# Norms as products with a diagonal of inverse roots, modulation as columns, an unsplit last feed-forward step and identity warm-ups

## What was changed

The pre-norm's rows are no longer scaled and shifted by VectorE. The turning of X becomes a product with a diagonal matrix of the inverse roots, and scale and shift are applied per partition (as columns) when the turned banks are read. In the pool stage the inverse roots are multiplied into the window bands, and the shift enters through a table of band sums, a new input. Three of the six pairs go, two products that turn the modulation rows to columns come. The last of the six feed-forward steps is made in full precision over all 160 columns at once. The warm-up products at the start change from a one-hot table in the fast format (24) to the identity in full precision (12).

```diff
-PAIRS = [... six ...]
+PAIRS = [(row_of(0, 1), row_of(0, 2)), (row_of(1, 1), POOL_ROW), (None, row_of(1, 2))]
-            keep_warm(WIN, 2 * PAUSE, bank[bank_of(("pos", 6, 0))])
+            warm_up(ident, PAUSE, bank[bank_of(("pos", 6, 0))])
...
             chunk_columns(0)
-            keep_warm(P, 2 * PAUSE, bank[bank_of(("pos", 6, 0))])
+            warm_up(ident, PAUSE, bank[bank_of(("pos", 6, 0))])
...
                     spread_pair(0)
-                    spread_pair(1)
+                    spread_columns(0)
...
+            def spread_columns(group):
+                out = claim(pe, ("columns", group))
+                pe.wait_ge(rows_ready, group + 1)
+                for q in range(4):
+                    last = pe.matmul(out[:, q * P:(q + 1) * P], rows[:, q * P:(q + 1) * P], ident, start=True, stop=True)
+                last.then_inc(ready, 1)
...
 def turn(layer, parts):
-                        last = pe.transpose(out[:, c * P:(c + 1) * P], hn[:, c0:c0 + P], ident)
+                        last = pe.matmul(out[:, c * P:(c + 1) * P], X[:, c0:c0 + P], diag[:, i // 2, :], start=True, stop=True)
...
 def ffn(layer, stage, held):                                        # TensorE
-                for s in range(NSTEP):
+                for s in range(LAST):
                     ...
+                            if s == 0 and kind == "gate" and k % 2 == 0:
+                                pe.wait_ge(turned_lo, 4 * layer + k // 2 + 1)
                     ...
+                n = P * seg_tiles(LAST)
+                for kind in ("gate", "up"):
+                    w = weights(pe, (kind, layer, LAST))
+                    out = claim(pe, (kind, layer, LAST))
+                    for t in range(seg_tiles(LAST)):
+                        for k in range(KT):
+                            last = pe.matmul(out[:, t * WIN:(t + 1) * WIN], w[:, k * n + t * P:k * n + (t + 1) * P], hT_all[:, k, :],
+                                             start=k == 0, stop=k == KT - 1)
+                    last.then_inc(ready, 1)
+                    if kind == "gate":
+                        turn_hidden(layer, LAST - 1)
...
+            def pre_rows(which):                                     # VectorE
+                with_eps(x_squared, 3 * PRES.index(which) + 1)
+                inverse_rows(2 * PRES.index(which) + 1)
+                if which == "pool":
+                    for i in range(2):
+                        v = slice(2 * i, 2 * i + 2)
+                        dve.tensor_scalar(bands[:, 0, v, :], bands[:, 0, v, :], inv[:, 0:1], None, ALU.mult).then_inc(inverse_placed, 1)
+                else:
+                    dve.tensor_scalar(diag[:, 0, :], ident, inv[:, 0:1], None, ALU.mult).then_inc(inverse_placed, 1)
+            def pool_sums(scale):
+                for k in range(KT):
+                    src = take(dve, ("pooled", k // 3))
+                    ins = dve.scalar_tensor_tensor(out=pooledT[:, k, :], in0=src[:, k % 3 * WIN:(k % 3 + 1) * WIN], scalar=mod_cols[:, scale, k:k + 1],
+                                                   in1=pooledT[:, k, :], op0=ALU.mult, op1=ALU.add)
+            def turned_rows(layer, scale, shift):
+                def whole(i):
+                    src = take(dve, ("turn", layer, i // 2))
+                    for k in (2 * i, 2 * i + 1):
+                        ins = dve.tensor_scalar(hT_all[:, k, 0:P], src[:, k % 4 * P:(k % 4 + 1) * P], mod_cols[:, scale, k:k + 1],
+                                                mod_cols[:, shift, k:k + 1], ALU.mult, ALU.add)
+                def low(i):
+                    v = slice(2 * i, 2 * i + 2)
+                    dve.wait_ge(turned_hi, 4 * layer + i + 1)
+                    dve.tensor_tensor(hT_lo[:, v, :], hT_all[:, v, 0:P], hT_hi[:, v, :].bitcast(F32), ALU.subtract).then_inc(turned_lo, 1)
+                whole(0)
+                for i in range(1, 4):
+                    whole(i)
+                    low(i - 1)
+                low(3)
...
             ffn(0, "wout", G1_0, A2_0, SH2_0, True)                  # VectorE
+            scale_pool()
             post_rows("down0", G2_0)
-            pre_rows("pool", A1_1, SH1_1)
+            pool_shift(SH1_1)
+            pre_rows("pool")
             post_left("down0", G2_0)
-            pre_left("pool", A1_1, SH1_1)
+            pre_left("pool")
             spread_done()
-            scale_pool()
+            pool_sums(A1_1)
...
+            pool.dma_start(band_sums[:, :, :], a["band_sums"]).then_inc(bands_landed, 16)   # after the branch product
             pool.wait_ge(window_added, 1)
             pool.dma_start(bands[:, :, :, :], a["bands"]).then_inc(bands_landed, 16)
```

More of the change, by code:

```diff
@@ L133, in units_in_order @@
         elif x[0] == "branch":
-            mixer += [("branch", i) for i in range(3)] + pair_units(0) + pair_units(1)
+            mixer += [("branch", i) for i in range(3)] + pair_units(0) + [("columns", 0)]
         elif x == ("mod", *GROUPS[0][-1], 3):
@@ L155, in units_in_order @@
             + y("wout") + halves(0) + ffn(0, "wout")
-            + y("down0") + [("post", "down0"), ("pre", "pool")] + [("pooled", i) for i in range(3)] + pair_units(4)
+            + y("down0") + [("post", "down0"), ("pre", "pool")] + [("pooled", i) for i in range(3)]
             + y("pool") + halves(1) + ffn(1, "pool")
@@ L170, in last_reads @@
     at = {x: i for i, x in enumerate(steps)}
-    last = {"rec": lambda x: ("rec", x[1], 1), "branch": lambda x: ("branch",), "gate": lambda x: ("up",) + x[1:]}
+    last = {"rec": lambda x: ("rec", x[1], 1), "branch": lambda x: ("branch",), "gate": lambda x: x if x[2] == LAST else ("up",) + x[1:]}
     return [at[last[x[0]](x) if x[0] in last else x] for x in ITEMS]
@@ L195, in banks @@
     for u in UNITS:
-        if u[0] in ("mods", "cmod", "stat") or u[0] == "pair" and u[1] > 1 and u[2] == 4:
+        if u[0] in ("mods", "cmod", "stat") or u[0] == "pair" and u[1] > 0 and u[2] == 4:
             b = 7
@@ L246, in splits_in_order @@
     for layer in range(2):
-        out += [(kind, layer, s, i) for s in range(NSTEP) for kind in ("gate", "up") for i in range(4)]
+        out += [(kind, layer, s, i) for s in range(LAST) for kind in ("gate", "up") for i in range(4)]
         out += [("down", layer, i // 4, i % 4) for i in range(FT)]
@@ L738, in ffn @@
             def ffn(layer, stage, held):
-                for i in range(2):
-                    taken(pe, ("turn", layer, i))
-                for s in range(NSTEP):
+                for s in range(LAST):
                     tiles = seg_tiles(s)
@@ L785, in pooled @@
                               start=k % 3 == 0, stop=False, skip_group_check=True)
                 left_sum("pre", "pool")
[L787 to L790, removed]
-                                     start=False, stop=k % 3 == 2 or k == KT - 1, skip_group_check=True)
-                    if k % 3 == 2 or k == KT - 1:
-                        last.then_inc(ready, 1)
@@ L802, in pool_product @@
                     pe.matmul(out[g // 2][:, g % 2 * LB:(g % 2 + 1) * LB], chosen(g // 2, POOL_ROW), rows[q, g % 2 * LB:(g % 2 + 1) * LB],
[L803 to L810, removed]
+                              start=g % 2 == 0, stop=False, skip_group_check=True)
                 for g in range(4):
@@ L814, in pool_product @@
                               rows[:, g % 2 * LB:(g % 2 + 1) * LB], start=True, stop=False)
+                pe.wait_ge(inverse_placed, 5)
+                for k in range(KT):
+                    e = D + k % 2 * P
+                    last = pe.matmul(sums[k // 3][:, k % 3 * WIN:(k % 3 + 1) * WIN], X[:, e:e + P], bands[:, 1, k // 2, :],
+                                     start=False, stop=k % 3 == 2 or k == KT - 1, skip_group_check=True)
+                    if k % 3 == 2 or k == KT - 1:
+                        last.then_inc(ready, 1)
+                w = weights(pe, ("pool",))
+                pe.wait_ge(pool_scaled, 1)
+                for g in range(4):
+                    taken(pe, ("pooled", (2 * g + 1) // 3))
+                    for e in range(2):
+                        last = pe.matmul(out[g // 2][:, g % 2 * LB:(g % 2 + 1) * LB], pooledT[:, 2 * g + e, 0:P],
+                                         w[:, (2 * g + e) * LB:(2 * g + e + 1) * LB], start=False, stop=g % 2 == 1 and e == 1, skip_group_check=True)
+                    if g % 2:
+                        last.then_inc(ready, 1)
                 for e in range(2):
@@ L906, in copy_pair @@
                 for half in range(2):
-                    if PAIRS[n][half] is not None and n not in DIRECT:
+                    if PAIRS[n][half] is not None:
                         for i in range(2):
@@ L1051, in turned_rows @@
             def turned_rows(layer):
[L1052 to L1063, removed]
+                for i in range(4):
+                    if i % 2:
+                        taken(act, ("turn", layer, i // 2))
+                    else:
```

(101 more changed lines are left out.)

190 lines of the change are left out of this document (75 added, 115 removed).

## What the kernel has to compute

```python
def rms_norm(x, g):
    return x * lax.rsqrt(jnp.mean(x * x, axis=-1, keepdims=True) + EPS) * g

def layer_forward(x, cond, p, h0):
    sh1, sc1, g1, sh2, sc2, g2 = modulation(cond, p['mod_w'], p['mod_b'])   # silu(cond) @ w + b, six parts
    h = rms_norm(x, p['mix_pre_g']) * (1.0 + sc1) + sh1
    y = rglru_mixer(h, ...) or pool_mixer(h, ...)
    x = x + g1 * rms_norm(y, p['mix_post_g'])
    h = rms_norm(x, p['ffn_pre_g']) * (1.0 + sc2) + sh2
    return x + g2 * rms_norm(swiglu(h, p['ffn_w_in'], p['ffn_w_out']), p['ffn_post_g'])

def swiglu(h, w_in, w_out):
    gate, up = jnp.split(h @ w_in, 2, axis=-1)
    return (jax.nn.silu(gate) * up) @ w_out

def pool_mixer(h, pool_w, pool_b, pool_scale):
    # per group of 256 channels: window mean of 2, 4, 8 or 16 tokens minus the token
    pooled = stack([centred_window_mean(groups[:, :, gi], win) - groups[:, :, gi] ...])
    return (einsum('btgc,gcd->btgd', pooled, pool_w) + pool_b) * pool_scale
```

## Where the time went without the edit

| | |
|---|---|
| timed runs | 607.83 us median |
| profiled execution | 608.27 us; span of its slowest core 606.5 us |
| busy: TensorE, VectorE, ScalarE | 95%, 67%, 52% |
| chain that ended last | PE 83%, DMA 6%, DVE 5%, ACT 3% |
| gate products of the mixer, full precision, 146 columns | L645 x512, 68.1 us (two passes to a product) |
| identity warm-ups after the pool product | L490 x24, 2.94 us |
| first and second modulation chunk | L535, 3.62 and 3.57 us; the third 1.88 us |
| split gate and up products of a last step | 5.8 us of TensorE |
| mean granted clock of the cores | 0.965 to 0.980 |

### Its profile

The page is one execution under the profiler, slowest core; times in us unless marked ns, Lnnn a source line. Parts: engine busy times, 40 slices in busy tenths (PEclk is TensorE's granted clock), DMA queues, the critical chain, the costliest instruction groups (busy, mean ns, idle before and its releaser), DMA issues.

```text
span 606.5 us, 11729 instructions; the slowest of 8 cores (597.4 to 606.5 us)
## 1 busy us (share of the span) xinstructions
PE 576.0 (95%) x4990; PEld 455.9 (75%) x4990; DVE 408.6 (67%) x599; ACT 316.6 (52%) x504; POOL 14.6 (2%) x32
## 2 busy tenths in 40 slices
PE   5789999999999998998979999999988999999997
PEld 5379877787898795893458778896765887889675
DVE  3956763435975984959667676676767776765864
ACT  3721411366068068492446667565646767655653
POOL 1150000000000000000000000000000000000000
PEclk8957999999999998998979999999999999999999
DMA  8999749999999499999886865589559178656911
GB/s 233 318 331 337 261 151 307 347 314 349 306 337 359 169 299 335 336 342 313 308 255 231 283 236 179 209 288 349 197 162 358 38 278 278 210 209 214 353 60 44
DMA packets 49076, 158.92 MB, mean 262 GB/s; under 512 B 1764, under 2 KB 11364, under 8 KB 42304
## 3 DMA queue, kind: packets, MB, share of 16 engines
q1 hardware_dynamic: 48320, 155.85, 76.3%
q0 software_dynamic: 560, 2.08, 1.0%
q10 hardware_dynamic: 144, 0.24, 0.1%
HBM read 157.50 MB, written 0.66 MB: 261 GB/s over the span
## 4 chain that ended last, share of the span: by engine, by line
PE 83%; DMA 6%; DVE 5%; ACT 3%; issue 1%; SPq 1%; DVEq 0%
PE bank L586 15%; PE bank L588 15%; PE bank L587 15%; PE bank L645 9%; PE bank L766 7%; PE bank L554 4%; DMA ring<-in_l_ffn_w_in 4%; PE bank L657 3%; PE bank L629 3%; DMA h<-in_x_slots 3%; PE bank L601 2%; PE bank L535 2%; PE bank L495 2%; PE bank L732 1%; PE bank L581 1%
## 5 line engine op out<-in xcount | busy, mean ns | idle before, releaser
L1450 DVE TENSOR_TENSOR w_lo<-ring,w_hi 128x1024 fp32r<-128x1024 f32 (+1 forms) x112 | 128.4, 1166 | 45.3 <-ACT w_hi L1014 44.2
L1014 ACT ACTIVATE w_hi<-ring 128x1024 fp32r<-128x1024 f32 (+1 forms) x112 | 111.4, 1014 | 48.4 <-PE bank L588 32.7
L586 PE MATMUL bank<-w_hi,hT_hi 128*128 128x512 f32 (+1 forms) x192 | 74.5, 388 | 2.9 <-DVE hT_lo L1456 2.9
L588 PE MATMUL bank<-w_lo,hT_hi 128*128 128x512 f32 (+1 forms) x192 | 73.1, 381 | 0.0
L587 PE MATMUL bank<-w_hi,hT_lo 128*128 128x512 f32 (+1 forms) x192 | 73.0, 380 | 0.0
L645 PEld LDWEIGHTS bank<-u,ring 128*128 128x128 f32 x512 | 66.9, 193 | 6.1 <-DMA ring<-in_gate_w 2.9
L645 PE MATMUL bank<-u,ring 128*128 128x146 f32 (+1 forms) x512 | 68.1, 295 | 2.4 <-DMA ring<-in_gate_w 2.0
L586 PE MATMUL bank<-h_hi,ring_split 128*128 128x350 f32 x168 | 59.0, 351 | 0.9 <-DVE h_lo L1321 0.9
L587 PE MATMUL bank<-h_hi,ring_split 128*128 128x350 f32 x168 | 54.4, 324 | 0.0
L588 PE MATMUL bank<-h_lo,ring_split 128*128 128x350 f32 x168 | 54.3, 323 | 0.0
L948 ACT ACTIVATE rec<-bank 128x350 f32<-128x350 f32 x24 | 10.2, 461 | 74.8 <-DVE u L1247 50.4
(11 more groups left out here) (178 smaller groups left out, 890.0 us busy)
## 6 DMA issues: line engine op xcount, KB each, us to landing
ring<-in_l_mod_w SPq DMA_DIRECT2D x20, 2048.0 KB, 17.3
ring<-in_l_ffn_w_in SPq DMA_DIRECT2D x16, 2048.0 KB, 14.4
ring<-in_gate_w SPq DMA_DIRECT2D x8, 2048.0 KB, 14.9
ring<-in_l_ffn_w_out SPq DMA_DIRECT2D x8, 2048.0 KB, 11.9
ring<-in_first_mod_w SPq DMA_DIRECT2D x4, 2048.0 KB, 26.4
extra<-in_l_ffn_w_in SPq DMA_DIRECT2D x4, 2048.0 KB, 9.4
h<-in_x_slots SPq DMA_DIRECT2D x8, 525.0 KB, 13.6
ring<-in_l_w_in SPq DMA_DIRECT2D x4, 1024.0 KB, 14.8
```

What stands on the lines that cost most here:

```text
L586: pe.matmul(out, x_hi, hi, start=first, stop=False)
L588: return pe.matmul(out, x_hi, lo, start=False, stop=final)
L1014: act.activation(w_hi[:, i % NSPLIT, 0:n], src, ACT.Copy).then_inc(hi_ready, 1)
L1450: dve.tensor_tensor(w_lo[:, i % NSPLIT, 0:n], src, w_hi[:, i % NSPLIT, 0:n].bitcast(F32), ALU.subtract).then_inc(lo_ready, 1)
```

## On the chip

The kernel now needs 1.1% less time.

The changed kernel takes 601.13 us (median of 4 runs) beside 607.0 us of the kernel before: ratio 0.9888, 95% interval 0.9855 to 0.9921, so 4.8 to 8.8 us less and 6.8 us at the middle. The forecast was 599.3 us in 594 to 605.5. The profiled execution has a span of 599.4 us (606.5 before). On the chip of the fifth and sixth experiment, dies ran at a lower granted clock in all executions of the kernel before, so these two experiments have no ratio and are read from the cores at a mean clock of 0.97 or more.

The account below looks back on a forecast made before the run. The matrix engine, busy 95% of the span, was taken to bound the kernel, with other things deciding at the start and between stages. Terms summed to 9.2 us, 8.5 taken off 607.8: 599.3 us, range 594 to 605.5.

Parts of the forecast that it names:

- the transfer: First feed-forward entry: released by a 21.58 us transfer, so its dropped pair gives nothing; added band-sum transfer may cost 1 us.
- the norms: Norms: scale and shift passes leave the path and turning starts in halves, saving about 1.2 us in each of two places.
- the start: Kernel start: identity passes restore the clock within the first run, shortening second run and first modulation chunks; 5 us counted.
- the last steps: Last feed-forward step: 32 products of about 0.29 us replace a 3.62 us remainder and 5.8 us split products; 0.3 saved per layer.
- the pool stage: Pool stage: dropped pair and earlier bias products would give 2 us, but VectorE evicts sums before its splits; 0.8 counted.
- dropped pair in step 1: First feed-forward stage, step 1: a pair of 1.00 + 1.07 us goes, replacing columns take 0.6; 1.4 us saved.
- The way to a loss that the forecast named: Start: clock stays 0.50, identity passes take 5.9 us, VectorE operations stall first gate products; 610 us; slower by over 0.5%: 0.05.

Follow-up runs that it names:

- fifth: The changed kernel with 28 identity warm-ups instead of 4 before the first turning and 22 instead of 12 before the second; landing to end 304.8 us on the mean.
- sixth experiment: The changed kernel with left-over rows' sums and turning made two to one pairs of products later; landing to end 303.2 to 304.8 us on four cores, against 305.5.

## Afterwards

### Why the prediction came out as it did

**The main cause.** The gain of 6.8 us has two causes of about equal size. The first is TensorE's clock at the start: with the identity warm-ups alone put into the kernel before, the time fell by 3.3 us (ratio 0.9946, 0.9918 to 0.9975). The second is the work taken from the later stages, where TensorE sets the time: with the whole change except the warm-ups, it fell by 4.0 us (ratio 0.9934, 0.9908 to 0.996). The ratios multiply to 0.9880 where 0.9888 was measured. The forecast had the total right (8.5 us forecast, 4.8 to 8.8 measured), but of its six terms two were about right, three were mis-sized and one had the wrong sign. That the total came out near is in part luck: two terms came out 5.9 us worse than forecast (the transfer and the norms) and three 3.9 us better (the start, the last steps and the pool stage). The terms, measured as differences of times on the slowest core of each profiled execution (core 1 before, core 7 after):

| term | forecast, us | measured, us |
|---|---|---|
| start, to the end of the branch product | -5 | -5.7 |
| transfer ahead of the first feed-forward stage | +1 | +3.1 |
| dropped pair in step 1 | -1.4 | -1.4 |
| last steps of both layers | -0.6 | -2.6 |
| norms, from X to the first remainder product, both layers | -2.4 | +1.4 |
| pool stage | -0.8 | -2.0 |
| sum | -9.2 | -7.2 (spans: -7.1) |

**Start: 5 us forecast, right at the place, less at the end.** The forecast was that identity passes in full precision bring the clock back within the first of the two runs of warm-ups and so shorten the second run and the products of two modulation chunks. They did: the first recurrent product came 4.2 us earlier on the mean of the cores and 6.9 us earlier on the latest (53.3 to 46.4 us). The kernel before is bound by its slowest core. Its two slowest, cores 1 and 7, are the two whose clock stayed at 0.50 through both runs; core 4, where the clock was back for the second run, ended 9 us sooner than they did. The cores between do not end in the order of their clocks (core 2, where the second run took 3.20 us, ended at 604.4 us, and core 0, with 3.53 us, at 598.7). What the forecast took wrongly from a window of core 1, at a clock of 0.50 from 42 to 48 us, is that all cores stood so. With the one-hot products of the kernel before widened to 256 columns, in the same fast format, the clock came back as well and the time fell by 5.3 us (ratio 0.9912), so full precision is not needed for it. The way to a loss that the forecast named, a clock that stays at 0.50 and identity passes of 5.9 us to a run, did not come: on the slowest first run, core 0 of the changed kernel, they took 5.41 us at half clock, and 2.92 us in the second run on every core.

The Trainium skill, "TensorE: Matmul & The Clock Gate", section "What's actually happening", says that the default state is throttled and that activity releases the throttle. The traces agree: on core 7 of the changed kernel the clock is 0.50 from 300 to 304 us, where TensorE makes nothing, and 1.00 from 312 to 316 us, where it is busy throughout. But on core 1 of the kernel before TensorE was recorded busy 4.00 of 4.00 us from 44 to 48 us, and the clock was 0.50.

**First feed-forward entry: 1 us of loss forecast for a new transfer; more was lost, for another reason.** The branch product, whose end frees ring slots for the first feed-forward weights, ended 4.4 us earlier, but these weights landed only 1.9 us earlier on the mean. In the windows from 270 to 286 us the DMA engines are at a share of 0.97 to 1.01, before (cores 1 and 4) and after (cores 5 and 7). With the transfer of the band sums moved behind these weights, they landed at 290.9 us instead of 290.7: the new transfer, which the forecast blamed, costs nothing that can be seen. A mean landing is known to 1 or 2 us only: with the whole change except the warm-ups it was 1.7 us later than before, although the first recurrent product came 1.5 us earlier. So where the lost 2 us went is not shown. The DMA engines are busy through the whole stretch, and why the same weights land at 287 us on some cores and at 293 us on others was not settled.

**The dropped pair: right in sum.** The forecast took 2.07 us of a pair of spreading products out of step 1 of the first feed-forward stage, put 0.6 us of column products in, and counted 1.4 us. Between two products of the left-over rows (the remainder products) of the first layer 16.4 us pass instead of 17.8 (336.5 to 352.9 against 339.5 to 357.2 us). The columns took 0.89 us; the other 0.2 us came from the products behind them.

**The last step: 0.3 us in each layer forecast, 1.3 measured.** The forecast put 32 full-precision products of 0.29 us, 9.3 us, in the place of a remainder product of 3.62 us and 5.8 us of split products. That saves 0.1 us and not the 0.3 that it wrote. The 32 unsplit products take 2 x 4.35 = 8.7 us, since one takes 0.27 us. The forecast also left out that the last step's hidden rows are no longer turned in the down projection (0.37 us and the 0.2 us around it). In layer 0 the third remainder product of the down projection came 5.56 us earlier, where the step before the last had come 4.26 us earlier.

**Pool stage: 0.8 us forecast, 2.0 measured.** The forecast was that VectorE must evict the window sums and then make its four weight splits of 4.63 us, and so gives back most of the dropped pair and of the bias products made earlier. The order held. The timeline of core 7 after (start us, us, engine, line, what):

```profile
445.79 0.55 DVE L1436 TENSOR_SCALAR bands<-bands,small 128x640 f32<-128x640 f32 x1
...
447.95 2.43 DVE L1453 SCALAR_TENSOR_TENSOR pooledT<-bank,mod_cols,pooledT 128x160 f32<-128x160 f32 x8 [1.54 <-PE bank L822]
450.29 4.63 DVE L1472 TENSOR_TENSOR w_lo<-extra,w_hi 128x1024 fp32r<-128x1024 f32 x4
```

VectorE does set the end of this stage: its splits end at 454.92 us, and it goes straight on to the two evictions of the product, from which X comes at 456.28 us. Before, the splits ended at 461.08 us and the second eviction still waited for the product, until 463.04 us; X came at 463.84 us. What was mis-sized is how much VectorE gives back. Counted from the start of the down projection's last left-over products, the splits end 18.3 us later instead of 18.9, and X comes 19.6 us later instead of 21.6: VectorE gave back none of the 2 us that the dropped pair and the earlier bias products free.

**Norms: 2.4 us of gain forecast, 1.4 us of loss measured. This step was wrong.** The forecast was that the scale and shift passes leave the path and that the turning starts in halves, which saves 1.2 us in each of two places. The passes did leave the path. In layer 1 the diagonal was begun 2.73 us after the new X, and the first turning product came 0.5 us earlier, counted from X. Yet from X to the first remainder product it took 20.3 us instead of 18.5 (1.8 us more), and in layer 0 20.5 instead of 20.9 (where the first gate products before were still at half clock, 0.43 us each). The first remainder product of layer 1 in the chains of core 1 before and of core 7 after, whose X came at 463.84 and 456.28 us:

```profile
482.32 3.63 PE bank L766 x128
...
476.55 3.63 PE bank L777 x128
```

On the other cores the loss is larger in layer 0, as five of the eight took 18.4 us there before: on the mean of the cores it is 1.4 us in each layer, 2.8 us in all. Two things took the gain back. A part of the timeline of core 7 after:

```profile
459.01 0.29 DVE L1431 TENSOR_SCALAR diag<-const,small 128x128 f32<-128x128 f32 x1
459.45 3.51 PE L735 MATMUL bank<-diag,X 128*128 128x128 f32 x16 [2.82 <-DVE diag L1431]
...
464.49 0.40 PE L602 MATMUL bank<-w_lo,hT_hi 128*128 128x512 f32 x1
...
464.73 0.42 ACT L1076 ACTIVATE hT_hi<-hT_all 128x256 fp32r<-128x256 f32 x1 [0.55 <-DVE hT_all L1480]
465.06 0.37 ACT L1046 ACTIVATE junk<-bank 128x256 f32<-128x256 f32 x1
...
465.66 0.35 PE L726 MATMUL bank<-small,const 128*128 128x1 f32 x2 [0.78 <-ACT junk L1046]
465.87 0.48 PE L600 MATMUL bank<-w_hi,hT_hi 128*128 128x512 f32 x1
```

and of core 1 before:

```profile
467.51 1.29 PE L724 MATMUL bank<-const,hn 128*128 128x128 f32 x8 [0.92 <-DVE hn L1420]
```

First, a transpose is recorded as one pass and a product with a diagonal as two: 8 passes became 16, and after 2.8 us of idle time these ran at a clock of 0.54, so 3.51 us took the place of 1.29. The forecast put the new products at the transposes' time. The clock's part differs by core: in layer 0 the 16 passes took 3.75 us on all eight cores, in layer 1 3.1 to 3.5 us on five and 2.02 us on three, whose clock stayed at 1.00 through the same idle time. With more warm-ups ahead of both turnings the 16 passes took 2.02 us at full clock, and the time from the landing of the first feed-forward weights to the end fell by 1.4 us on the four cores where the warm-ups did not overshoot. The Trainium skill, "FP8 and Floating Point Precision", section "TensorE Precision Notes", gives four passes through the array for true FP32. By that an estimate for 128 columns is 4 x 128 / 2.4 GHz = 0.21 us; the trace, which records two instructions to such a product, has 0.25 us.

Second, the start in halves was given back after six products. The sum of the left-over rows stands there in TensorE's order; it waits for ScalarE, which now rounds four parts of the turned rows first, each behind a read of VectorE. TensorE stands still for 0.78 us before the sum, and 1.1 us are lost with it. With the sums moved some products later, the wait was gone and the time from landing to end fell by 1.7 us over both layers, on the mean of four cores of one execution (303.2 to 304.8 us against 305.5). At equal clock the second layer's part is 0.9 us.

**What stays open.** How much of the start's gain the transfers before the first feed-forward stage absorb differs from core to core: the landing of the first feed-forward weights moved by 1.9 us on the mean and by 3.9 us on the slowest core. No experiment took this apart. Nor was a kernel measured with both repairs of the norms, the fuller warm-ups and the later sums.

### What to carry to other kernels

Read the granted clock on every core and not only on the one whose page is shown: here the two cores whose clock came back last were the two slowest, and TensorE was recorded as busy on them all the while. When one pass is replaced by a product of another kind, price the product by a row of that kind and at the clock that the idle time before it leaves. When a consumer is let start earlier in parts, look at what stands next in its order, since a small product that waits for another engine gives the lead back.

### What the runs showed of the hardware that was not expected

- Fast-format products of a full weight load take 0.22 us each at half clock with 128, 160 or 256 columns (24 in 5.36, 5.41 and 5.42 us). In the runs with 256 columns, or with the identity in full precision, the first chunk product took 1.95 us on all eight cores; in the two programs with 128 and 160 columns it took 2.62 to 3.64 us.
- In one and the same program the moment at which the clock comes back differs by core: the second run of 24 one-hot products took 2.87 us on core 4 and 5.36 us on cores 1 and 7. After the same idle time of 2.8 us the clock of the changed kernel stayed at 1.00 on cores 0, 3 and 4 and had fallen to 0.50 for a part of the next products on the other five.
- At full clock a product in full precision of 128 by 128 with 160 columns takes 0.27 us back to back (32 passes in 4.35 us), and with 128 columns 0.25 us (16 passes in 2.02 us); a transpose of 128 by 128 takes 0.16 us.
